# Blocks of the next stage cut into four pieces and issued between the short products of a DeltaNet sample chunk

## The chip, the cores and the metric

The kernel runs on one core of a Trainium2 chip, in one launch. The metric is the device time of one execution in microseconds; less is better. TensorE (PE) multiplies into eight PSUM banks, VectorE (DVE) and ScalarE (ACT) empty them, GpSimd (POOL) works on SBUF alone, and SyncE (SP) issues the DMAs. Engines run their own instruction lists and meet at semaphores. TensorE's granted clock (PEclk in the profile) is shown as a share of 2.4 GHz: 1.00 is 2.4 GHz, 0.50 is 1.2 GHz.

## The reference

One step of a decoder layer over 272 prompt tokens (16 meta tokens and 256) and 8 sample sequences of 4 tokens. The part that matters here is the gated DeltaNet mixer, for each of 8 heads in chunk form:

```
v_new = value - kcd @ S                               # old state read
o     = (q * exp(G)) @ S + qk @ v_new                 # outputs
S_new = S * exp(GL) + (k * exp(GL - G)).T @ v_new     # state update
```

The prompt has one state per head, each sample sequence its own (8 sequences by 8 heads by 128x128). After it come a GLA mixer, the merge, and a mixture of 32 small experts. Every input column goes through `p = h @ w_in`, of which the GLA queries are four column blocks of 128.

## The kernel before

The 304 tokens stand in three chunks of 128, 128 and 48; the third holds the last 16 prompt tokens and the 32 sample tokens. The program is five stages (`front`, `delta`, `gla`, `merge`, `experts`) with a barrier of all engines between them. The change is in the third chunk (c = 2) of `delta`, and each engine's order there is written out by hand; nothing schedules it.

A **block** (`block_of_slot`, lines 269 to 279) is one 128-column block of the input projection for all 304 tokens: 24 products on all 128 rows of the array, three for each of eight k-blocks (weights and activations are split in a high and a low part), collected in one PSUM bank. `delta` computes four such blocks for `gla`, and ACT moves each to `QK` (line 1006).

TensorE's list for the sample chunk, lines 1280 to 1315, is: `old_states` and `old_values` (old states read), `values` (L1210, new values), `rows` (L1262 and L1264, the new values copied by a product to the partitions that the row updates need), `updates(r)` (L1274; r = 0 to 3 stands for two heads each; four groups g, each of four products with 4 rows of the array, from partitions 32g to 32g+3, into bank g), the eight outputs (L1297, 112 rows) and the prompt's state update (L1302, 16 rows) behind `updates(0)`, then block 0, and blocks 1 to 3 behind `updates(1)` to `updates(3)`, each block whole. An fp32 product with these operands appears in the trace as two instructions, so a group is 8 rows of the trace and `updates(r)` 32; a block's products are one each.

DVE empties each update bank into the sample states: for r = 0 and 1 the states were multiplied by their decay on ACT before (`decay`, L991) and DVE adds one 128x512 product (L1104); for r = 2 and 3 DVE does decay and add in four smaller instructions for each group (L1109). `prompt_state` (L1078 and L1079) is the prompt's state. SP stores two heads after each r (L884) and the prompt's state last (L886); the next stage's first loads (L1361, L1362) wait until all of these stores have landed.

Of the kernel before, what the change touches and what calls it, by code (L numbers as in the profile page):

```python
# [25 lines left out]
ACT = mybir.ActivationFunctionType  # L26
# [3 lines left out]
KB = D // 128  # L30
# [34 lines left out]
def units(n):  # L65

    return sum(3 if N_VB <= k < N_Z or k >= N_WO else 2 for k in range(n))
# [41 lines left out]
class Core:  # L109
# [156 lines left out]
    def arrived(self, pe, n):  # L266
        pe.wait_ge(self.ring_in[n % SLOTS], 16 * (n // SLOTS + 1))

    def block_of_slot(self, pe, n, q, b, HI, xh=None, xl=None):

        xh, xl = xh or (lambda j: self.hH[:, j, :]), xl or (lambda j: self.hL[:, j, :])
        pe.wait_ge(self.w_lo, n + 1)
        h, lo = (w.rearrange("p (j c) -> p j c", j=KB) for w in (HI[n % 3], self.LOW[:, n % SLOTS, :]))
        c = slice(128 * q, 128 * q + 128)
        for j in range(KB):
            self.nc.tensor.matmul(self.psum[b][:, 0:NT], h[:, j, c], xh(j), start=(j == 0), stop=False)  # L276
            self.nc.tensor.matmul(self.psum[b][:, 0:NT], h[:, j, c], xl(j), start=False, stop=False)  # L277
            ins = self.nc.tensor.matmul(self.psum[b][:, 0:NT], lo[:, j, c], xh(j), start=False, stop=(j == KB - 1))  # L278
        ins.then_inc(self.unit_done, 1)

    def first_block(self, pe, HI, arriving):

# [544 lines left out]
def delta(k):  # L827
# [16 lines left out]
    OLD = [[buf[hh][bB], buf[hh][bB2]] for hh in range(2)]  # L844
    QK = k.carve(0, 8 * NT, 8, NT)
    blocks_before = units(N_QB)

    def both(hh):

# [94 lines left out]
    def _(act):  # L944
        for c in range(3):
# [30 lines left out]
            if c < 2:  # L976
                for k in range(3):
                    for hh in range(2):
                        w, b0 = buf[hh], 4 * hh
                        act.wait_ge(s["lz_done"], 6 * c + 2 * k + hh + 1)  # L980
                        nc.scalar.activation(w[bD0], bank4(b0 + 2, l), ACT.Copy).then_inc(s["x_ready"], 1)
            else:
                for hh in range(2):
                    act.wait_ge(s["old_done"], hh + 1)
                    nc.scalar.activation(OLD[hh][0], bank4(4 * hh + 2), ACT.Copy).then_inc(s["old0_ready"], 1)

                def decay(h):

                    for b in range(8):
                        st = sample_state(h)[:, b, :]  # L990
                        ins = nc.scalar.activation(st, st, ACT.Copy, scale=egl3[:, 1 + b, h:h + 1])  # L991
                    ins.then_inc(s["decayed"], 1)
                for hh in range(2):
                    decay(hh)
                    act.wait_ge(s["r_ready"], 3 + hh)
                    nc.scalar.activation(buf[hh][bDT][64:64 + l, :, :], bank4(4 * hh)[64:64 + l], ACT.Copy).then_inc(s["qs_ready"], 1)
                for hh in range(2):
                    act.wait_ge(s["row0_done"], hh + 1)
                    nc.scalar.activation(VR[hh][0], bank4(4 * hh + 3), ACT.Copy).then_inc(s["row0_ready"], 1)
                decay(2)  # L1000
                decay(3)
                act.wait_ge(s["o_done"], 5)
                nc.scalar.activation(oaT[:, :, 256:NT], psum[6][:, 0:384].rearrange("p (h t) -> p h t", h=8), ACT.Copy).then_inc(s["oT_ready"], 1)
                for b in range(4):
                    act.wait_ge(unit_done, blocks_before + b + 1)
                    nc.scalar.activation(QK[:, b, :], psum[4 + b][:, 0:NT], ACT.Copy, scale=128 ** -0.5).then_inc(s["qk_ready"], 1)
                    if b == 1:
                        core.high_part(act, N_QB + 2, core.HQ, core.HQ[0])
            if c < 2:
                for hh in range(2):  # L1010
                    i, b0 = 2 * c + hh, 4 * hh
# [5 lines left out]
    def _(dve):  # L1017
        link = Chain(dve, s["dve_c"])
        for c in range(3):
# [50 lines left out]
            def prompt_state(hh):  # L1070
                hs = slice(4 * hh, 4 * hh + 4)
                dve.wait_ge(s["ds_done"], 2 * c + hh + 1)
                d = bank4(4 * hh + 3 if c < 2 else 5 + 2 * hh, 128)
                if c == 0:
                    nc.vector.tensor_copy(S[:, hs, :], d).then_inc(s["s_ready"], 1)
                else:
                    e = egl[:, 1, hs] if c == 1 else egl3[:, 0, hs]
                    link(nc.vector.tensor_tensor(S[:, hs, :], S[:, hs, :], bc_last(e, 128), ALU.mult))  # L1078
                    nc.vector.tensor_tensor(S[:, hs, :], S[:, hs, :], d, ALU.add).then_inc(s["s_ready"], 1)  # L1079
            if c < 2:  # L1080
                for hh in range(2):
                    if c:
                        residual(hh)
                    new_values(hh)
                    prompt_state(hh)
            else:
                for hh in range(2):
                    dve.wait_ge(s["old_done"], hh + 1)
                    nc.vector.tensor_copy(OLD[hh][1], bank4(4 * hh + 3)).then_inc(s["old1_ready"], 1)
                residual(0)  # L1090
                residual(1)
                new_values(0)
                new_values(1)
                for hh in range(2):
                    dve.wait_ge(s["row1_done"], hh + 1)
                    nc.vector.tensor_copy(VR[hh][1], bank4(4 * hh)).then_inc(s["row1_ready"], 1)
                for r in range(4):
                    if r < 2:
                        dve.wait_ge(s["decayed"], 2 * r + 2)
                    for g in range(4):  # L1100
                        dve.wait_ge(s["su_done"], 4 * r + g + 1)
                        if r < 2:
                            st = SA[:, 2 * r:2 * r + 2, g::4, :]
# [12 lines left out]
    @block.tensor  # L1116
    def _(pe):
# [5 lines left out]
        for c in range(3):  # L1123
# [110 lines left out]
            else:  # L1234
# [31 lines left out]
                def updates(r):  # L1266
# [10 lines left out]
                def next_block(b):  # L1277

                    core.block_of_slot(pe, N_QB + b // 2, b % 2, 4 + b, [core.HQ[b // 2]] * 3)
# [12 lines left out]
                updates(0)  # L1292
                pe.wait_ge(s["at_ready"], 6)
                o = psum[6][:, 0:384].rearrange("p (h t) -> p h t", h=8)
                for h in range(8):
                    hh, q = divmod(h, 4)
                    ins = mm(o[:, h, :], buf[hh][bDT][0:112, q, :], buf[hh][bAT][0:112, q, 0:l], start=True, stop=True)  # L1297
                ins.then_inc(s["o_done"], 1)
                pe.wait_ge(s["row0_ready"], 2)
                for hh in range(2):  # L1300
                    for h in range(4):
                        ins = mm(bank4(5 + 2 * hh)[:, h, :], Kd[0:TAIL, 2, 4 * hh + h, :], buf[hh][bDT][0:TAIL, h, :], start=True, stop=True)  # L1302
                    ins.then_inc(s["ds_done"], 1)
                pe.wait_ge(s["row1_ready"], 2)
                next_block(0)
                updates(1)
                pe.wait_ge(s["s_ready"], 5)
                next_block(1)
# [1136 lines left out]
```

## Time and profile before

| | us |
|---|---|
| median of 3 runs | 930.96 (925.15 to 933.14) |
| profiled execution, its own time | 929.58 |
| its span, first to last instruction | 927.9 |
| PE busy in the span | 860.5 (93%) |
| mean granted clock | 0.939 |
| sample chunk, `values` to the next stage's first product | 276.26 to 330.43 |

Times in the profile are counted from the span's start. A row of the timeline is a run of like instructions; the space between the starts of two rows that follow each other is what the first run took on its engine, since a product's own duration reaches into the next one's. "4*128" is the part of the array that a product uses: 4 rows, 128 columns.

### The profile page before, as it was taken

How to read it: one execution, taken by the hardware profiler on the slowest of the kernel's cores; microseconds unless marked ns; L12 is line 12 of the kernel's file. 1: busy time of each engine (PE TensorE's matmuls, PEld its weight loads, DVE VectorE, ACT ScalarE, POOL GpSimd, SP SyncE). 2: the span in 40 equal slices, each digit the busy share in tenths (PEclk: the TensorE clock that was granted, in tenths of full speed). 3: DMA queues.
4: the chain of work that ended last, by engine and by line, in shares of the span. 5: the costliest groups of instructions: out<-in, count | busy, mean ns of one | idle time of the engine just before them, and what ended most of it. 6: DMA issues, size and time to landing. Idle time of an engine off the chain costs nothing. (4 is left out here: it accounts for less than half of the span.)

```text
span 927.9 us, 16207 instructions
## 1 busy us (share of the span) xinstructions
PE 860.5 (93%) x6828; PEld 715.9 (77%) x6828; DVE 410.2 (44%) x691; ACT 303.3 (33%) x604; POOL 212.3 (23%) x241
## 2 busy tenths in 40 slices
PE   8999988989799989999789999997999999999984
PEld 6988877989777979675589999996996565666451
DVE  4688874545433432155666331662352222222223
ACT  6685464232142135232564444333101100110003
POOL 8511307474300110000553005656000000000000
PEclk7999999999865799999699999999989999999998
DMA  8933107000001369502745454441478999999991
GB/s 232 300 119 112 43 1 197 1 1 1 1 8 46 91 206 321 181 6 91 237 141 167 152 171 148 166 152 46 140 320 369 422 420 420 421 420 420 420 399 58
DMA packets 98021, 175.51 MB, mean 189 GB/s; under 512 B 9076, under 2 KB 84436, under 8 KB 85605
## 3 DMA queue, kind: packets, MB, share of 16 engines
q1 hardware_dynamic: 97944, 174.42, 52.3%
q8 instruction: 56, 0.92, 0.4%
q14 instruction: 21, 0.17, 0.1%
HBM read 163.13 MB, written 10.95 MB: 188 GB/s over the span
## 5 line engine op out<-in xcount | busy, mean ns | idle before, releaser
L276 PE MATMUL ps<-rounded,rounded 128*128 128x304 f32 x632 | 200.5, 317 | 5.6 <-ACT arena L1790 2.8
L278 PE MATMUL ps<-rounded,rounded 128*128 128x304 f32 x632 | 195.4, 309 | 0.0
L277 PE MATMUL ps<-hL,rounded 128*128 128x304 f32 x504 | 156.6, 311 | 0.0
L276 PEld LDWEIGHTS ps<-rounded,rounded 128*128 128x128 f32 x632 | 123.4, 195 | 17.6 <-issue 12.3
L278 PEld LDWEIGHTS ps<-rounded,rounded 128*128 128x128 f32 x632 | 123.4, 195 | 0.0
L264 DVE TENSOR_TENSOR rounded<-ring,rounded 128x2048 fp32r<-128x2048 f32 x33 | 76.9, 2331 | 58.7 <-ACT rounded L258 58.3
L264 POOL TENSOR_TENSOR rounded<-ring,rounded 128x2048 fp32r<-128x2048 f32 x15 | 68.8, 4590 | 146.8 <-ACT rounded L258 146.6
L277 PEld LDWEIGHTS ps<-hL,rounded 128*128 128x128 f32 x504 | 99.6, 198 | 0.4 <-issue 0.2
L258 ACT ACTIVATE rounded<-ring 128x2048 fp32r<-128x2048 f32 x48 | 91.4, 1910 | 19.1 <-PE ps L278 16.2
L1130 PE MATMUL ps<-arena 128*128 128x128 f32 (+1 forms) x576 | 64.7, 277 | 1.6 <-DVE arena L1035 1.1
L1130 PEld LDWEIGHTS ps<-arena 128*128 128x128 f32 (+1 forms) x576 | 62.2, 192 | 3.2 <-DVE arena L1035 1.9
L2239 DVE TENSOR_TENSOR arena<-arena,ps 128x512 f32<-128x512 f32 (+1 forms) x48 | 32.9, 685 | 60.2 <-PE ps L2370 60.2
L2315 PEld LDWEIGHTS ps<-arena 128*128 128x128 f32 x384 | 44.0, 192 | 5.9 <-issue 5.9
L2370 PE MATMUL ps<-oaT,arena 128*128 128x512 f32 (+1 forms) x96 | 47.8, 620 | 0.7 <-ACT oaT L2119 0.7
L2315 PE MATMUL ps<-arena 128*128 128x128 f32 x384 | 46.0, 277 | 0.0
L665 DVE SCALAR_TENSOR_TENSOR arena<-arena,small 128x328 f32<-128x328 f32 x72 | 43.7, 607 | 2.6
L277 PE MATMUL ps<-rounded,rounded 128*128 128x304 f32 x128 | 38.6, 301 | 0.0
L2292 PEld LDWEIGHTS ps<-masks 128*128 128x128 f32 x284 | 35.1, 199 | 4.2 <-issue 4.2
L2292 PE MATMUL ps<-masks 128*128 128x128 f32 x284 | 36.8, 285 | 0.3 <-PEq L1976 0.3
L2210 DVE TENSOR_TENSOR arena<-ps,small 128x512 f32<-128x512 f32 x16 | 11.1, 691 | 58.4 <-PE ps L2315 58.4
L2370 PEld LDWEIGHTS ps<-oaT,arena 128*128 128x128 f32 (+1 forms) x96 | 12.9, 166 | 29.3 <-issue 14.9
L1760 POOL TENSOR_TENSOR arena<-oaT 128x304 f32<-128x304 f32 x8 | 11.9, 1502 | 102.4 <-POOLq L1697 100.0
(404 smaller groups left out, 1564.3 us busy)
## 6 DMA issues: line engine op xcount, KB each, us to landing
ring<-in_w_in SPq DMA_DIRECT2D x36, 1024.0 KB, 7.2
ring<-in_expert_w_gate SPq DMA_DIRECT2D x16, 1024.0 KB, 20.9
ring<-in_expert_w_up SPq DMA_DIRECT2D x16, 1024.0 KB, 16.0
ring<-in_expert_w_down SPq DMA_DIRECT2D x16, 1024.0 KB, 24.0
arena<-in_expert_w_down SPq DMA_DIRECT2D x12, 1024.0 KB, 21.2
arena<-in_expert_w_gate SPq DMA_DIRECT2D x12, 1024.0 KB, 21.6
arena<-in_expert_w_up SPq DMA_DIRECT2D x12, 1024.0 KB, 24.4
ring<-in_w_proj_a SPq DMA_DIRECT2D x4, 1024.0 KB, 4.8
```

Of the source, the lines that this page charges most:

```text
L258: self.nc.scalar.activation(HI[n % 3] if home is None else home, self.ring[:, n % SLOTS, :], ACT.Copy).then_inc(self.w_hi, 1)
L264: on.tensor_tensor(self.LOW[:, n % SLOTS, :], self.ring[:, n % SLOTS, :], HI[n % 3] if home is None else home, ALU.subtract).then_inc(self ...
L276: self.nc.tensor.matmul(self.psum[b][:, 0:NT], h[:, j, c], xh(j), start=(j == 0), stop=False)
L277: self.nc.tensor.matmul(self.psum[b][:, 0:NT], h[:, j, c], xl(j), start=False, stop=False)
L278: ins = self.nc.tensor.matmul(self.psum[b][:, 0:NT], lo[:, j, c], xh(j), start=False, stop=(j == KB - 1))
L665: ins = nc.vector.scalar_tensor_tensor(o, x[:, r:XW - 3 + r], cw[:, r, b:b + 1], o, ALU.mult, ALU.add)
L1130: ins = mm(bank4(b, l)[0:l, h, :], lhs[0:l, h, 0:l], rhs[0:l, h, 0:l], start=True, stop=True)
L1760: nc.gpsimd.tensor_tensor(SQ[h % 2][:, 0, :], oaT[:, h, :], oaT[:, h, :], ALU.mult).then_inc(s["sq_ready"], 1)
L2239: V.tensor_tensor(x, x, psum[6 + u % 2][0:L[c], :], ALU.add).then_inc(s["y_added"], 1)
L2292: mm(o, ident, ident, start=True, stop=True)
L2315: ins = mm(o, XN[:, c, ch], P[i % 2][:, c, :], start=(c == 0), stop=(c == 2))
L2370: mm(psum[6 + u % 2][0:L[c], :], PT[i % 2][:, T0[c]:T0[c] + L[c]], OG[:, 512 * half:512 * half + 512], start=True, stop=True).then_inc(s[" ...
```

## The change

A block can be issued in pieces: `block_part` takes a range of k-blocks, and four pieces of six products make a block. Block 0 stands in pieces between `values` and `rows`; blocks 1 to 3 stand in pieces behind each group of `updates(0)`, `updates(1)` and `updates(2)`. The outputs stand two behind each group of `updates(1)`, in bank 5 instead of 6. The prompt's update is cut in two halves, behind r = 1 and r = 2. Blocks use banks 6, 4, 6, 4. ACT decays the heads of r = 2 as well, so that DVE has one instruction a group for three r. The prompt's second half is added on DVE after r = 3.

```diff
-    def block_of_slot(self, pe, n, q, b, HI, xh=None, xl=None):
+    def block_part(self, pe, n, q, b, HI, js, xh=None, xl=None):
...
-        for j in range(KB):
+        for j in js:
...
@@ scalar
+                block_out(0)
                 decay(2)
                 decay(3)
                 act.wait_ge(s["o_done"], 5)
-                nc.scalar.activation(oaT[:, :, 256:NT], psum[6]...
-                for b in range(4):
-                    act.wait_ge(unit_done, blocks_before + b + 1)
...
+                nc.scalar.activation(oaT[:, :, 256:NT], psum[5]...
+                block_out(1)
+                decay(4)
+                decay(5)
+                block_out(2)
+                core.high_part(act, N_QB + 2, core.HQ, core.HQ[0])
+                block_out(3)
@@ vector
-                    if r < 2:
+                    if r < 3:
                         dve.wait_ge(s["decayed"], 2 * r + 2)
...
-                    if r == 0:
+                    if r == 1:
                         prompt_state(0)
-                        prompt_state(1)
+                prompt_state(1)
@@ tensor
+                        if between is not None:
+                            between(2 * g)
+                            between(2 * g + 1)
+                        if beside is not None:
+                            part(beside, g)
...
+                part(0, 0)
                 values(0)
+                part(0, 1)
                 values(1)
+                part(0, 2)
                 rows(0)
+                part(0, 3)
                 rows(1)
                 pe.wait_ge(s["kr0_in"], 16 * 8)
                 pe.wait_ge(s["row0_ready"], 1)
-                pe.wait_ge(s["row1_ready"], 1)
-                updates(0)
+                pe.wait_ge(s["row1_ready"], 2)
+                updates(0, 1)
...
+                pe.wait_ge(s["qk_ready"], 1)
+                updates(1, 2, outputs)
+                prompt_update(0)
+                pe.wait_ge(s["qk_ready"], 2)
                 pe.wait_ge(s["kr1_in"], 16 * 8)
-                updates(2)
+                updates(2, 3)
                 pe.wait_ge(s["oT_ready"], 5)
-                next_block(2)
-                updates(3)
-                pe.wait_ge(s["s_ready"], 6)
-                next_block(3)
+                prompt_update(1)
+                updates(3, None)
```

In the rows of order, a row is a product (or a run of like ones, as the program has them). `rounded_49` and `hL` are the activations' two parts, `rounded_51`, `rounded_52` and `rounded_50` the weights'. Line numbers of the changed kernel are its own: its L277 to L279 are the block's products, L1276 and L1278 `rows`, L1288 `updates`, L1303 the outputs, L1310 the prompt's update.

TensorE, from the last of the old values to the first update group, before:

```order
L1257 MATMUL ps<-arena,masks 112x512
L1210 MATMUL ps<-arena 48x128 x8
L1262 MATMUL ps<-arena,masks 128x512
L1264 MATMUL ps<-arena,masks 128x512
L1262 MATMUL ps<-arena,masks 128x512
L1264 MATMUL ps<-arena,masks 128x512
L1274 MATMUL ps<-arena 128x128 x16
```

and in the changed kernel the last part of it, from the first `rows` to the first group:

```order
L1278 MATMUL ps<-arena,masks 128x512
L277 MATMUL ps<-rounded_49,rounded_51 128x304
L278 MATMUL ps<-hL,rounded_51 128x304
L279 MATMUL ps<-rounded_49,rounded_50 128x304
L277 MATMUL ps<-rounded_49,rounded_51 128x304
L278 MATMUL ps<-hL,rounded_51 128x304
L279 MATMUL ps<-rounded_49,rounded_50 128x304
L1276 MATMUL ps<-arena,masks 128x512
L1278 MATMUL ps<-arena,masks 128x512
L1288 MATMUL ps<-arena 128x128 x4
```

A piece of six now stands ahead of each `values` and each `rows`; behind the last `rows` the first update group follows with nothing between, as before, but is four products and not sixteen.

TensorE in `updates(1)` of the changed kernel, one group and the next; before, L1274 stood sixteen in a row here:

```order
L1288 MATMUL ps<-arena 128x128 x4
L1303 MATMUL ps<-arena 128x48 x2
L277 MATMUL ps<-rounded_49,rounded_52 128x304
L278 MATMUL ps<-hL,rounded_52 128x304
L279 MATMUL ps<-rounded_49,rounded_50 128x304
L277 MATMUL ps<-rounded_49,rounded_52 128x304
L278 MATMUL ps<-hL,rounded_52 128x304
L279 MATMUL ps<-rounded_49,rounded_50 128x304
L1288 MATMUL ps<-arena 128x128 x4
L1303 MATMUL ps<-arena 128x48 x2
```

Between two groups of four update products there are now two outputs and six block products; in `updates(0)` and `updates(2)` the same without the outputs.

DVE at the end of the stage in the changed kernel, from the row updates of r = 0 and 1 on; before, all four prompt instructions stood behind r = 0 and L1109 ended the list with 32:

```order
L1118 TENSOR_TENSOR arena<-arena,ps 128x4x128 x8
L1092 TENSOR_TENSOR arena<-arena,small 128x512
L1093 TENSOR_TENSOR arena<-arena,ps 128x512
L1118 TENSOR_TENSOR ring<-ring,ps 128x4x128 x4
L1123 SCALAR_TENSOR_TENSOR ring<-ring,small,ps 128x128 x16
L1092 TENSOR_TENSOR arena<-arena,small 128x512
L1093 TENSOR_TENSOR arena<-arena,ps 128x512
```

The second half of the prompt's state is now DVE's last work in the stage, and SP's last store waits for it.

## Rows read from the trace of the kernel before

**Rows 1.** The page, busy time of each engine.
```profile
PE 860.5 (93%) x6828; PEld 715.9 (77%) x6828; DVE 410.2 (44%) x691; ACT 303.3 (33%) x604; POOL 212.3 (23%) x241
```
**Rows 2.** Stretches: start:end, us, busy us (instructions) of each engine, PEclk, DMA share, GB/s.
```profile
276.26:279.68 3.42, 2.93 (x19) 2.11 (x19) 2.65 (x4) 2.31 (x7) 0.00 (x0) 1.00 0.00 0
279.68:285.15 5.47, 5.47 (x8) 1.68 (x6) 0.69 (x1) 2.20 (x6) 0.00 (x0) 0.50 0.00 0
285.15:290.21 5.06, 5.06 (x34) 4.84 (x33) 2.76 (x4) 3.66 (x13) 0.00 (x0) 0.50 0.00 0
290.21:297.49 7.28, 7.28 (x33) 6.97 (x32) 2.07 (x3) 0.49 (x1) 0.00 (x0) 0.50 0.48 146
297.49:303.57 6.08, 6.08 (x25) 6.07 (x24) 1.38 (x2) 0.00 (x0) 0.00 (x0) 0.50 0.00 0
303.57:306.98 3.41, 3.41 (x37) 3.10 (x36) 1.96 (x4) 0.42 (x1) 0.00 (x0) 1.00 0.00 0
306.98:310.40 3.42, 3.42 (x16) 3.42 (x15) 0.52 (x1) 0.00 (x0) 0.00 (x0) 0.50 0.64 194
310.40:313.81 3.41, 3.41 (x38) 3.23 (x38) 1.02 (x4) 2.11 (x2) 0.00 (x0) 1.00 0.37 113
313.81:320.64 6.83, 6.83 (x30) 6.61 (x28) 3.20 (x13) 0.11 (x1) 4.55 (x1) 0.50 0.40 114
320.64:324.05 3.41, 3.41 (x37) 3.11 (x36) 1.91 (x8) 0.42 (x1) 0.00 (x0) 1.00 0.30 84
324.05:327.46 3.41, 3.41 (x16) 3.41 (x15) 2.32 (x9) 0.00 (x0) 0.00 (x0) 0.50 0.04 11
327.46:330.43 2.97, 1.40 (x11) 1.18 (x10) 0.00 (x0) 0.45 (x2) 0.04 (x1) 1.00 1.00 281
```
**Rows 3.** Timeline, TensorE in the sample chunk: start, us, instruction, count, idle before.
```profile
278.83 1.27 PE L1262 MATMUL ps<-arena,masks 48*128 48x512 f32 x2
279.89 1.91 PE L1264 MATMUL ps<-arena,masks 48*128 48x512 f32 x2
...
285.15 5.13 PE L1274 MATMUL ps<-arena 4*128 4x128 f32 x32
290.21 3.65 PE L1297 MATMUL ps<-arena 112*128 112x48 f32 x16
293.79 3.78 PE L1302 MATMUL ps<-arena 16*128 16x128 f32 x16
297.49 0.62 PE L276 MATMUL ps<-rounded,rounded 128*128 128x304 f32 x1
297.91 0.46 PE L277 MATMUL ps<-hL,rounded 128*128 128x304 f32 x1
...
303.76 2.82 PE L1274 MATMUL ps<-arena 4*128 4x128 f32 x32
306.51 0.41 PE L276 MATMUL ps<-rounded,rounded 128*128 128x304 f32 x1
```
**Rows 4.** Timeline, TensorE, narrow windows inside the run of L1302.
```profile
294.38 2.76 PE L1302 MATMUL ps<-arena 16*128 16x128 f32 x12
...
296.72 0.84 PE L1302 MATMUL ps<-arena 16*128 16x128 f32 x3
```
**Rows 5.** Timeline, DVE: row copy, prompt's state, last row updates.
```profile
285.25 0.69 DVE L1096 COPY arena<-ps 128x512 f32<-128x512 f32 x1 [2.72 <-PE ps L1264]
295.89 0.69 DVE L1078 TENSOR_TENSOR arena<-arena,small 128x512 f32<-128x512 f32 x1 [4.89 <-PE ps L1302]
322.14 4.22 DVE L1109 SCALAR_TENSOR_TENSOR ring<-ring,small,ps 128x128 f32<-128x128 f32 x16 [5.14 <-PE ps L1274]
```
**Rows 6.** Timeline, SP's last store and TensorE at the next stage's start.
```profile
327.44 1.36 SPq L886 DMA_DIRECT2D out_sd_p<-arena  x1
...
330.43 0.38 PE L276 MATMUL ps<-rounded,rounded 128*128 128x304 f32 x1 [1.57 <-PEq L1319]
335.01 1.12 PE L1562 MATMUL ps<-arena,lrT 17*128 17x512 f32 x2 [1.01 <-DMA arena<-in_gla_gate_bias]
```

More of the change, by code:

```diff
@@ L267, in arrived @@
         pe.wait_ge(self.ring_in[n % SLOTS], 16 * (n // SLOTS + 1))
-    def block_of_slot(self, pe, n, q, b, HI, xh=None, xl=None):
+    def block_part(self, pe, n, q, b, HI, js, xh=None, xl=None):
         xh, xl = xh or (lambda j: self.hH[:, j, :]), xl or (lambda j: self.hL[:, j, :])
-        pe.wait_ge(self.w_lo, n + 1)
+        if js[0] == 0:
+            pe.wait_ge(self.w_lo, n + 1)
         h, lo = (w.rearrange("p (j c) -> p j c", j=KB) for w in (HI[n % 3], self.LOW[:, n % SLOTS, :]))
         c = slice(128 * q, 128 * q + 128)
-        for j in range(KB):
+        for j in js:
             self.nc.tensor.matmul(self.psum[b][:, 0:NT], h[:, j, c], xh(j), start=(j == 0), stop=False)
@@ L278, in block_of_slot @@
             ins = self.nc.tensor.matmul(self.psum[b][:, 0:NT], lo[:, j, c], xh(j), start=False, stop=(j == KB - 1))
-        ins.then_inc(self.unit_done, 1)
+        if js[-1] == KB - 1:
+            ins.then_inc(self.unit_done, 1)
+    def block_of_slot(self, pe, n, q, b, HI, xh=None, xl=None):
+        self.block_part(pe, n, q, b, HI, range(KB), xh, xl)
     def first_block(self, pe, HI, arriving):
@@ L846, in delta @@
     blocks_before = units(N_QB)
+    BB = (6, 4, 6, 4)
     def both(hh):
@@ L999, in _, with block_out @@
                     nc.scalar.activation(VR[hh][0], bank4(4 * hh + 3), ACT.Copy).then_inc(s["row0_ready"], 1)
+                def block_out(b):
+                    act.wait_ge(unit_done, blocks_before + b + 1)
+                    nc.scalar.activation(QK[:, b, :], psum[BB[b]][:, 0:NT], ACT.Copy, scale=128 ** -0.5).then_inc(s["qk_ready"], 1)
+                block_out(0)
                 decay(2)
@@ L1002, in _ @@
                 act.wait_ge(s["o_done"], 5)
-                nc.scalar.activation(oaT[:, :, 256:NT], psum[6][:, 0:384].rearrange("p (h t) -> p h t", h=8), ACT.Copy).then_inc(s["oT_ready"], 1)
-                for b in range(4):
-                    act.wait_ge(unit_done, blocks_before + b + 1)
-                    nc.scalar.activation(QK[:, b, :], psum[4 + b][:, 0:NT], ACT.Copy, scale=128 ** -0.5).then_inc(s["qk_ready"], 1)
-                    if b == 1:
-                        core.high_part(act, N_QB + 2, core.HQ, core.HQ[0])
+                nc.scalar.activation(oaT[:, :, 256:NT], psum[5][:, 0:384].rearrange("p (h t) -> p h t", h=8), ACT.Copy).then_inc(s["oT_ready"], 1)
+                block_out(1)
[4 more added lines that the diff above has]
+                block_out(3)
             if c < 2:
@@ L1072, in prompt_state @@
                 dve.wait_ge(s["ds_done"], 2 * c + hh + 1)
-                d = bank4(4 * hh + 3 if c < 2 else 5 + 2 * hh, 128)
+                d = bank4(4 * hh + 3 if c < 2 else 7 - 2 * hh, 128)
                 if c == 0:
@@ L1101, in _ @@
                         dve.wait_ge(s["su_done"], 4 * r + g + 1)
-                        if r < 2:
-                            st = SA[:, 2 * r:2 * r + 2, g::4, :]
+                        if r < 3:
+                            st = (SA if r < 2 else SB)[:, 2 * (r % 2):2 * (r % 2) + 2, g::4, :]
                             ins = nc.vector.tensor_tensor(st, st, psum[g][:, :].rearrange("p (h x v) -> p h x v", h=2, x=2), ALU.add)
@@ L1264, in rows, with updates @@
                     mm(psum[4 * hh][:, :], ROWS[1], buf[hh][bDT][0:l, :, :], start=True, stop=True).then_inc(s["row1_done"], 1)
-                def updates(r):
+                def updates(r, beside, between=None):
                     hh = r // 2
@@ L1275, in updates, with part, outputs, prompt_update @@
                         ins.then_inc(s["su_done"], 1)
-                def next_block(b):
-                    core.block_of_slot(pe, N_QB + b // 2, b % 2, 4 + b, [core.HQ[b // 2]] * 3)
+                        if between is not None:
[3 more added lines that the diff above has]
+                            part(beside, g)
+                def part(b, g):
+                    core.block_part(pe, N_QB + b // 2, b % 2, BB[b], [core.HQ[b // 2]] * 3, range(2 * g, 2 * g + 2))
+                def outputs(h):
+                    hh, q = divmod(h, 4)
+                    ins = mm(psum[5][:, 48 * h:48 * h + 48], buf[hh][bDT][0:112, q, :], buf[hh][bAT][0:112, q, 0:l], start=True, stop=True)
+                    if h == 7:
+                        ins.then_inc(s["o_done"], 1)
+                def prompt_update(hh):
+                    for h in range(4):
+                        ins = mm(bank4(7 - 2 * hh)[:, h, :], Kd[0:TAIL, 2, 4 * hh + h, :], buf[hh][bDT][0:TAIL, h, :], start=True, stop=True)
+                    ins.then_inc(s["ds_done"], 1)
                 pe.wait_ge(s["sa_in"], 16 * 8)
@@ L1290, in _ @@
                 pe.wait_ge(s["row0_ready"], 1)
-                pe.wait_ge(s["row1_ready"], 1)
-                updates(0)
+                pe.wait_ge(s["row1_ready"], 2)
+                updates(0, 1)
                 pe.wait_ge(s["at_ready"], 6)
[L1294 to L1298, printed above, removed]
-                pe.wait_ge(s["row0_ready"], 2)
[L1300 to L1308, printed above, removed]
+                pe.wait_ge(s["row0_ready"], 2)
+                pe.wait_ge(s["qk_ready"], 1)
+                updates(1, 2, outputs)
+                prompt_update(0)
+                pe.wait_ge(s["qk_ready"], 2)
                 pe.wait_ge(s["kr1_in"], 16 * 8)
-                updates(2)
+                updates(2, 3)
                 pe.wait_ge(s["oT_ready"], 5)
-                next_block(2)
-                updates(3)
-                pe.wait_ge(s["s_ready"], 6)
-                next_block(3)
+                prompt_update(1)
+                updates(3, None)
     ctx.close()
```

## The prediction

> **What bounds the kernel now.** I began with the page: TensorE is busy for 93% of the span [rows 1], so the kernel's time is TensorE's time, stage by stage, and a change in one stage moves what comes behind it by as much. Next, the stretches of the sample chunk [rows 2]. The reader is to see two things there. From 279.68 to 327.46 TensorE has no pause (busy equals length in every row), so no wait is left to fill. And the granted clock changes: 0.50 (1.2 GHz) from 279.68 to 303.57, then four rises to 1.00 and three falls. Beside the timeline [rows 3], each rise stands in or at the end of a whole block: 303.57 is 6.08 us after block 0 began, 310.40 is 3.9 us after block 1 began at 306.51. Each fall stands behind updates on 4 rows of the array: these fill 303.76 to 306.51 and the clock is low from 306.98. It was low as well through 279.68 to 297.49, with TensorE always busy, but with products on 4, 16, 48 and 112 rows (the last ones only 48 columns long). So what the clock follows here is not pauses but long runs of full products.
>
> **The price of a group that stands alone.** Today 32 update instructions take 5.06 us at 1.2 GHz, 0.158 each, and 2.75 us at 2.4 GHz [rows 3]. Those of neighbouring g use different rows of the array. The row next to it for instructions that all use the same rows is L1302: two of the sixteen take 293.79 to 294.38, eleven take 294.38 to 296.72, three take 296.72 to 297.49, when another kind follows [rows 3, 4]. The eleven give 0.213 each; the first two lose 0.16 at their entry, the last three 0.13 at their exit. A group behind which a block product on all rows must come has no neighbour to run beside. Its bounds are 8 x 0.158 = 1.27 us and 8 x 0.213 = 1.70 us, entry and exit apart. I take 1.70, since the changed order makes a group just what the run of L1302 is, one run on the same rows; the lower end stays in the range. The Trainium skill, "TensorE: Matmul & The Clock Gate", Part 3, says that a weight load passes running products only when their row groups differ, and that products keep their order; by that it would be the upper price too, and the change takes away an overlap that was there. The sum does not need it.
>
> A piece of six block products at 1.2 GHz is 6 x 0.254 = 1.52 us: block 0 runs from 297.49 to 303.76, and its second product starts 0.42 after the first, 0.17 more than the pace, so (6.27 - 0.17) / 24 = 0.254 [rows 3]. Its exit has no row; I take 0.10, near the 0.13 of L1302, with bounds of 0 and 0.35. One round of group and piece at 1.2 GHz is then 1.70 + 1.52 + 0.16 + 0.13 + 0.17 + 0.10 = 3.78 us. Today the same work in long runs is 5.06 / 4 + 6.27 / 4 = 2.83 us at 1.2 GHz, so each of twelve rounds costs 0.95 us more before any change of the clock.
>
> **The sum, step by step.**
> - Head, to the first update. Today 276.26 to 285.15 = 8.89 us. Four pieces come in, at 2.4 GHz, since the clock is 1.00 there [rows 2] and pieces are full products: 6 x 0.14 = 0.84 each (eleven take 1.40 in the last stretch of [rows 2], a little less), and about 0.37 of entries and exits, between half and all of the 0.56 at 1.2 GHz: +4.9. With pieces between them `rows` should keep the clock, 1.06 for a pair [rows 3], four pairs 4.2 instead of 278.83 to 285.15 = 6.3: -2.1. The pause ahead of the second `values`, 0.49 (2.93 busy of 3.42, [rows 2]), is covered by a piece: -0.5. Head 11.2 us, end 287.45.
> - The wait that is added: `updates(0)` waits for the second row copy on DVE, because block 1 writes bank 4, which it reads. Today that copy runs beside the updates, 0.69 us [rows 5]; now it stands on the path with about 0.08 at each end: +0.85. Everything on TensorE is behind it. Updates start at 288.3.
> - The clock. Behind the last piece of block 0 come 2.1 us of `rows`, 0.85 us of wait and a group of 4-row products, some 3.9 us without a full product; after 2.75 us of updates it fell today. So it falls there, or within the first round. Once low, it sees no more than six full products at a time, 1.7 us, where the runs that brought a rise were 6.1 and 3.9 us. So it stays at 1.2 GHz to the end of the stage.
> - Updates with blocks 1 to 3: 12 rounds x 3.78 = 45.4. Outputs: 290.21 to 293.79 = 3.6 [rows 3], at the same clock as today. Prompt's update in two halves: 2 x (1.70 + 0.29) = 4.0, today 3.70. `updates(3)` in one run: 5.1. Together 58.1 us, less 1.5 for what still runs at 2.4 GHz at first (0 to 3). End at 344.9; today block 3 ends at 328.9.
> - Tail. Today a block covers DVE's last updates. Now the last four small instructions (4.22 / 16 x 4 = 1.05), then the prompt's second half, two instructions of 0.7, and about 0.2 of signals [rows 5], and only then SP's last store. From that store to the next stage's first product it is 327.44 to 330.43 = 3.0 [rows 6]. Tail 5.6: the next stage begins at 350.5 instead of 330.43, +20.1.
> - Next stage. It begins at 1.2 GHz: its first block takes 306.51 to 311.59 or 297.49 to 303.76 (5.1 or 6.3) instead of 3.4, +1.7 to +2.9; the 1.01 us for which it waits today for the gate weights [rows 6] lies under that. +0.7.
>
> What costs nothing: block 0's move to SBUF now stands ahead of two decays on ACT, and these are needed only by DVE's part of `updates(1)`, 15 us later. TensorE's two waits for such moves (0.42 us each) lie behind a run of rows or behind the prompt's update. The two decays that ACT gains (about 4.9 us) end some 20 us ahead of `updates(3)`, which needs what DVE makes of them. DVE saves 4 x (1.05 - 0.69) us in r = 2, where it is not waited for. If the clock held, these covers would shrink to some 6 us and still be enough.
>
> The sum is +20.8 on the profiled execution's 929.58: 950.4 us. The runs' median is 930.96, 1.4 above it; I take half of that: **951 us**.
>
> **Rivals.**
> 1. The clock is given back for one round of updates and block: it falls later than I think, or rises in between. For it: pieces are half of each round, which no stretch of today's shows. Against it: the runs above. At 2.4 GHz a round is about half, 2.0 to 2.1, so each four rounds save 6.7 us: 944 with one such stretch (chance 0.09), 938 with two (0.06).
> 2. The overlap of groups survives a block piece, so that a group is 1.27 with no entry or exit: 12 x 0.72 = 8.6 less, 942. For it: today's rows show it; against it: a block product takes all rows. Chance 0.07.
> 3. The other side: the clock heeds pauses alone. TensorE's longest pause ahead of the tail is 0.85 us, so all would run at 2.4 GHz: 12 x 2.07 + 1.9 + 2.1 + 2.8 = 31.6 us from 288.3, with the tail 325.5, or 4.9 earlier than today, less 0.7 to 1.7 in the next stage: 926, not slower. It decides if 279.68 to 303.57 was low for another reason than its products; that stretch of 24 us without pause at 0.50 [rows 2] speaks against it. The same page of the Trainium skill, "Why this matters for your kernels", tells to keep TensorE busy without long idle gaps, and by that alone it would come out so; this trace does not agree, with 5.47 busy of 5.47 us at 0.50. Chance 0.05.
>
> **How the numbers follow.** My forecast has 0.70; 0.03 is left for what I do not see. The other exits (0 to 0.35, 12 times), the start at 2.4 GHz (0 to 3 us) and the spread of today's runs, 925.15 to 933.14, put its own range at 946 to 957. Down to 941 the range takes in rival 2 and the first form of rival 1. One per cent, about what tells this kernel from no change, is 9.3 us, so slower begins at 940.3: forecast, rival 2 and the first form of rival 1 make 0.86. The second form of rival 1, rival 3 and a little of the unseen are within 1%: 0.12. Faster would need 2.4 GHz throughout and more than that gives: 0.02.
>
> **What would show it.** In the profile after: PEclk 1.00 to about 286 to 290, then 0.50 to beyond 345 in one stretch; L1288 in twelve lone groups of eight instructions, each about 2.0 us from its first start to the next block product; a TensorE wait of about 0.8 us ahead of the first group, on DVE; 5 to 6 us between the last update and the next stage; that stage's first product near 350. I am wrong if PEclk shows 1.00 between 290 and 340, or if a lone group takes less than 1.5 us.

## The result and the profile after

| | before | after |
|---|---|---|
| median of 4 runs, us | 929.81 (925.15 to 933.14) | **947.83** (946.46 to 950.78) |
| profiled execution: span, us | 927.9 | 945.9 |
| sample chunk, its first product to the next stage's first, us | 276.26 to 330.43 = 54.17 | 274.41 to 347.00 = 72.59 |
| next stage, first product to first gate product, us | 330.43 to 335.01 = 4.58 | 347.00 to 352.72 = 5.72 |

The changed kernel is slower: ratio 1.0225, interval 1.0177 to 1.0273. The median before is 929.81 and not 930.96, because a fourth run of 928.65 is in it. The page after, the rows that answer to [rows 1] and the clock:

```profile
PE 875.6 (93%) x6828; PEld 728.3 (77%) x6828; DVE 408.8 (43%) x679; ACT 307.5 (33%) x620; POOL 212.8 (22%) x241
...
PEclk7999999999785559999699999999989999999998
```

The same 6828 products keep TensorE busy for 15.1 us longer. The three digits of 5 are slices 13 to 15 of 945.9 / 40 = 23.65 us each, 283.8 to 354.7: the sample chunk. The stretches of that chunk, for [rows 2] (start:end, length, busy time of each engine, PEclk, DMA share, GB/s):

```profile
274.41:285.58 11.17, 10.29 (x51) 6.46 (x49) 4.12 (x6) 5.11 (x16) 0.00 (x0) 1.00 0.00 0
285.58:287.05 1.47, 1.47 (x11) 1.35 (x12) 0.24 (x1) 1.47 (x7) 0.00 (x0) 1.00 0.02 6
287.05:347.00 59.95, 55.05 (x224) 48.67 (x223) 14.91 (x32) 10.42 (x31) 4.57 (x2) 0.50 0.22 66
347.00:351.91 4.91, 4.91 (x19) 4.91 (x20) 2.29 (x1) 1.89 (x1) 0.90 (x1) 0.50 0.60 173
```

The clock is 1.00 through the head and for 1.47 us of the first round, and from 287.05 it is 0.50 to the end of the stage and 4.91 us into the next. Of the 59.95 us in the third row TensorE is busy for 55.05; the rest is the pause at the stage's end. So for 55 us TensorE was fully busy, a third of it with full products (12 x 1.52 us), and had 1.2 GHz. TensorE's timeline, for [rows 3] (start, us, line and kind, part of the array, count, idle before):

```profile
285.58 1.12 PE L1288 MATMUL ps<-arena 4*128 4x128 f32 x8 [0.88 <-DVE arena L1110]
286.63 0.41 PE L277 MATMUL ps<-rounded,rounded 128*128 128x304 f32 x1
...
288.12 2.07 PE L1288 MATMUL ps<-arena 4*128 4x128 f32 x8
290.12 0.62 PE L277 MATMUL ps<-rounded,rounded 128*128 128x304 f32 x1
...
291.94 2.07 PE L1288 MATMUL ps<-arena 4*128 4x128 f32 x8
...
335.26 2.07 PE L1310 MATMUL ps<-arena 16*128 16x128 f32 x8
337.13 4.97 PE L1288 MATMUL ps<-arena 4*128 4x128 f32 x32
347.00 0.59 PE L277 MATMUL ps<-rounded,rounded 128*128 128x304 f32 x1 [4.90 <-PEq L1343]
```

A lone group of eight update instructions takes 288.12 to 290.12 = 2.00 us, its round 288.12 to 291.94 = 3.82. The last updates, 32 in one run, take 4.97 us at the same clock, 1.24 for a group. One microsecond inside a lone group and one inside that run show why (the first number in brackets counts TensorE's instructions):

```profile
288.70:289.70 1.00, 1.00 (x6) 1.00 (x6) 0.00 (x0) 0.75 (x3) 0.00 (x0) 0.50 0.00 0
338.20:339.20 1.00, 1.00 (x10) 1.00 (x11) 0.12 (x1) 0.00 (x0) 0.00 (x0) 0.50 0.67 192
```

Six instructions against ten, at one clock. In the lone group each starts 0.21 us or more behind the one before it; in the middle of the run two groups' instructions start in pairs, 0.05 us apart or less. The added wait stands in the first row of the timeline, 0.88 us. At the end TensorE waits 4.90 us for the stage's barrier. DVE's and SP's rows there, for [rows 5, 6]:

```profile
284.74 0.69 DVE L1110 COPY arena<-ps 128x512 f32<-128x512 f32 x1 [2.24 <-PE ps L1278]
...
339.08 4.22 DVE L1123 SCALAR_TENSOR_TENSOR ring<-ring,small,ps 128x128 f32<-128x128 f32 x16 [4.84 <-PE ps L1288]
...
343.94 0.69 DVE L1093 TENSOR_TENSOR arena<-arena,ps 128x512 f32<-128x512 f32 x1
```

```profile
334.26 10.06 SPq L891 DMA_DIRECT2D out_sd_s<-ring  x4
344.65 1.09 SPq L893 DMA_DIRECT2D out_sd_p<-arena  x1
```

DVE's last small update ends at 343.30, the prompt's state at 344.63; SP's last store is issued from 344.65 to 345.74, and the next stage starts 1.26 us behind that.

### The profile page after: what moved, and what is told of

It is laid out like the page before. It is cut to its first block and busy times, and to the rows that moved or that the text cites. A ratio compares the mean times of both kernels' runs of the same rounds, so it can differ in the third digit from the quotient of the medians.

```text
span 945.9 us, 16210 instructions
## 1 busy us (share of the span) xinstructions
PE 875.6 (93%) x6828; PEld 728.3 (77%) x6828; DVE 408.8 (43%) x679; ACT 307.5 (33%) x620; POOL 212.8 (22%) x241
## 5 line engine op out<-in xcount | busy, mean ns | idle before, releaser
L277 PE MATMUL ps<-rounded,rounded 128*128 128x304 f32 x632 | 203.2, 322 | 8.9 <-PEq L1343 4.9
L279 PE MATMUL ps<-rounded,rounded 128*128 128x304 f32 x632 | 196.2, 311 | 0.0
L277 PEld LDWEIGHTS ps<-rounded,rounded 128*128 128x128 f32 x632 | 123.7, 196 | 23.3 <-issue 17.7
L279 PEld LDWEIGHTS ps<-rounded,rounded 128*128 128x128 f32 x632 | 124.1, 196 | 0.0
L264 DVE TENSOR_TENSOR rounded<-ring,rounded 128x2048 fp32r<-128x2048 f32 x33 | 76.8, 2328 | 58.1 <-ACT rounded L258 57.5
```

Source lines behind the costliest of these rows:

```text
L264: on.tensor_tensor(self.LOW[:, n % SLOTS, :], self.ring[:, n % SLOTS, :], HI[n % 3] if home is None else home, ALU.subtract).then_inc(self ...
```

## The experiments

Theory A is the prediction's: the short pieces cost the clock, the overlap of neighbouring groups, and the cover of the stage's end. Line numbers below are each kernel's own. Ratios are to the kernel before, run on the same chip between the others; its median was 929.65 us (921.65 to 937.33, 19 runs) for whole blocks and for useless products between the pieces, and 931.11 (923.44 to 937.27, 26 runs) for the other ratios. These spreads are wide, and the clock has a part in them: of the 26 runs the fastest had a mean granted clock of 0.944 and the slowest 0.931, and with the same products ahead of it the chunk begins at 272.2 in one profile and at 276.6 in another. A verdict below therefore rests on rows of the stage first, and on the whole time second. Differences to the change are taken between medians (its own is 947.83).

### Whole blocks again

```diff
-                updates(0, 1)
+                updates(0, None)
+                whole(1)
...
-                updates(1, 2, outputs)
+                updates(1, None)
+                for h in range(8):
+                    outputs(h)
+                whole(2)
...
-                updates(2, 3)
+                updates(2, None)
+                whole(3)
```

`whole(b)` issues the four pieces of a block one behind the other. The head, the banks and the waits of the change stay.

> Blocks 1 to 3 whole, each behind its four update groups; the outputs in one run ahead of block 2; all else as in the changed kernel (block 0 in pieces in the head, same tail). Theory A (groups of updates that stand alone lose their overlap, and no run of full products is long enough to bring the clock back): updates(0) to (2) take 5.1 us each at 1.2 GHz or 2.8 at 2.4 instead of four times 2.0, the clock rises in each block, in sum 18 to 24 us less than the changed kernel: 924 to 930 us. Rival B (what costs is the waits and the uncovered tail, the pieces are only so many more switches): nine switches fewer at 0.56 us, 5 us less: 943 us, with the clock at 1.2 GHz throughout as before.

Measured: 930.18 us (10 runs), ratio 1.0016 (0.9975 to 1.0056). TensorE's timeline:

```profile
285.70 2.79 PE L1288 MATMUL ps<-arena 4*128 4x128 f32 x32 [0.88 <-DVE arena L1110]
...
293.48 2.82 PE L1288 MATMUL ps<-arena 4*128 4x128 f32 x32
...
304.09 3.63 PE L1288 MATMUL ps<-arena 4*128 4x128 f32 x32
...
323.36 0.59 PE L277 MATMUL ps<-rounded,rounded 128*128 128x304 f32 x1 [5.36 <-PEq L1353]
```

and two of its stretches:

```profile
288.59:292.01 3.42, 3.42 (x15) 3.42 (x16) 0.83 (x2) 0.99 (x4) 0.00 (x0) 0.50 0.54 162
292.01:298.83 6.82, 6.82 (x65) 6.52 (x65) 2.48 (x4) 0.58 (x2) 0.00 (x0) 1.00 0.34 104
```

The order alone is worth 947.83 - 930.18 = 17.7 us, a little less than A's 18 to 24. The chunk takes 274.52 to 323.36 = 48.84 us. The clock falls at 288.59, behind the first run of updates, but comes back at 292.01 inside block 1, as it did before. The wait of 0.88 us and the uncovered end (5.36 us here) are still there, so these two were not the main loss, and rival B (943, with the clock at 1.2 GHz throughout) is out.

### Useless full products between the pieces

```diff
                         if beside is not None:
                             part(beside, g)
+                            if r == 2:
+                                pe.wait_ge(s["s_ready"], 5)
+                            filler(3, 5 if r == 0 else 7)
+
+                def filler(n, bank):
+                    for _ in range(n):
+                        mm(psum[bank][:, 384:512], ident, ident, start=True, stop=True)
...
+                filler(4, 5)
                 pe.wait_ge(s["kr0_in"], 16 * 8)
```

> The changed kernel with work added that is of no use: three 128x128x128 fp32 products on all 128 rows behind each of the twelve block pieces, and four in the wait ahead of the first update group. 40 products, 0.43 us each at 1.2 GHz, 0.21 at 2.4. Theory A: with them full products make up most of each round, the clock stays at 2.4 GHz, a round takes 2.1 + 0.65 = 2.8 us instead of 3.8, and the kernel gets 10 to 16 us FASTER than the changed one: 932 to 938 us. Rival B (the clock is not what makes the rounds slow): 36 x 0.43 + 0.8 us are added, some 15 us slower: 962 us or, where the clock rises but did not matter, no faster than 948.

Measured: 935.25 us (927.91 to 938.93, 10 runs), ratio 1.0045 (1.0005 to 1.0085): 40 products more, and 12.6 us less than the change. TensorE's timeline (a filler product shows as two rows):

```profile
283.50 1.15 PE L1288 MATMUL ps<-arena 4*128 4x128 f32 x8
...
285.51 0.83 PE L1302 MATMUL ps<-masks 128*128 128x128 f32 x6
286.27 1.15 PE L1288 MATMUL ps<-arena 4*128 4x128 f32 x8
```

and its clock:

```profile
283.50:322.42 38.92, 38.92 (x298) 36.03 (x299) 10.38 (x17) 11.72 (x34) 4.53 (x1) 1.00 0.25 75
```

The same lone groups and the same pieces now run at 2.4 GHz for all twelve rounds. A round takes 283.50 to 286.27 = 2.77, of which 0.76 is filler: 2.01 for what took 3.82. So the clock is worth 1.8 us in each round that the change ran at 1.2 GHz, some 20 us in eleven of them, more than the whole loss. The filler in the rounds gives back 12 x 0.76 = 9.1 of it; the four products in the wait cost next to nothing, 1.1 us where 0.88 was idle. What the clock follows here is full products, not pauses: in the rounds TensorE was as busy without the filler. The filler products have 128 rows and 128 columns; no run tells which of the two counts. From the first update to the next stage it is 46.07 us (283.50 to 329.57) instead of 61.42.

### Full products in the wait alone

```diff
+                def filler(n):
+                    for _ in range(n):
+                        mm(psum[5][:, 384:512], ident, ident, start=True, stop=True)
...
+                filler(4)
                 pe.wait_ge(s["kr0_in"], 16 * 8)
```

> The change with four useless full products (fp32, 128x128 by 128) in the 0.88 us wait ahead of the first group, and none in the rounds. Theory A (the rounds themselves can't hold the clock: half of each is 4-row products): the clock still falls, within the first four rounds, and then stays at 1.2 GHz to the end of the stage; each round before the fall saves 3.8 - 2.1 = 1.7 us, so 2 to 6 us less than the change: 942 to 946. Rival B (it was the pause of 0.88 us that lost the clock, and the rounds would have kept it): 2.4 GHz throughout, 12 rounds of about 2.1, 926 to 930.

Measured: 948.73 us (946.65 to 950.23, 4 runs), ratio 1.0165 (1.0108 to 1.0221). Its stretches:

```profile
286.86:297.55 10.69, 10.69 (x74) 9.26 (x73) 3.44 (x5) 4.82 (x17) 0.00 (x0) 1.00 0.05 15
297.55:342.87 45.32, 40.44 (x170) 36.17 (x169) 12.40 (x28) 8.02 (x22) 4.56 (x2) 0.50 0.28 84
```

The wait was not what lost the clock for good: with it filled the clock stays through the first four rounds, falls at 297.55, in the fifth, all the same, and stays low. That is what A says, but for one round (it expected the fall within the first four), and rival B (926 to 930) is out. But the time that I expected, 942 to 946, did not come. The chunk is shorter by 6.3 us (276.62 to 342.87 = 66.25, against 72.59), of which the chunk's later start takes back 2.2. At the next stage this kernel is 4.1 us ahead of the change (342.87 against 347.00), and it loses that later. The largest piece goes in the one long stretch at 1.2 GHz of a later stage, of the change and of this kernel:

```profile
454.30:474.78 20.48, 12.70 (x41) 8.02 (x37) 14.28 (x23) 8.51 (x8) 8.78 (x6) 0.50 0.75 243
```

```profile
447.74:475.05 27.31, 19.95 (x71) 14.43 (x71) 18.48 (x30) 9.34 (x10) 10.28 (x6) 0.50 0.64 199
```

The low stretch is 27.31 us long instead of 20.48, at the same part of the program; the same products are 4.0 us ahead of the change's in front of it (447.74 against 451.72) and 1.0 behind it (475.40 against 476.38), and the last product of all is 2.3 us later. That is one profile of each; that it is so in every execution is not shown.

### Pieces twice as large

```diff
-                        if between is not None:
-                            between(2 * g)
-                            between(2 * g + 1)
-                        if beside is not None:
-                            part(beside, g)
+                        if g % 2 == 0:
+                            continue
+                        if between is not None:
+                            for h in range(2 * g - 2, 2 * g + 2):
+                                between(h)
+                        if beside is not None:
+                            part(beside, g - 1)
+                            part(beside, g)
```

> The change with its pieces doubled: 12 products behind every second group instead of 6 behind each, outputs four at a time behind every second group; all else as in the change. Theory A without a rise of the clock: a pair of groups on neighbouring rows 2.53 + 0.35, a double piece 3.05 + 0.27, 6.2 us instead of two rounds of 3.82, six times 1.44 = 8.6 less: 939. Theory A with the clock: 12 full products in a row at 1.2 GHz are 3.05 us, near the 3.9 us of block 1 that brought a rise before, so I expect 2.4 GHz in some of the rounds and 928 to 937. Rival C (neighbouring groups do not overlap, only the entries and exits are saved, the clock stays low): 6 times 0.53 = 3.2 less, 944 to 945.

Measured: 937.15 us (927.74 to 940.83, 10 runs), ratio 1.0035 (0.9996 to 1.0074), 10.7 less than the change. TensorE's timeline:

```profile
291.62 3.09 PE L1288 MATMUL ps<-arena 4*128 4x128 f32 x16
294.64 0.62 PE L277 MATMUL ps<-rounded,rounded 128*128 128x304 f32 x1
...
297.81 1.71 PE L1288 MATMUL ps<-arena 4*128 4x128 f32 x16
```

and four stretches:

```profile
290.73:297.56 6.83, 6.83 (x32) 6.30 (x31) 1.38 (x2) 0.92 (x4) 0.00 (x0) 0.50 0.20 60
297.56:300.97 3.41, 3.41 (x30) 3.12 (x30) 1.28 (x2) 0.00 (x0) 0.00 (x0) 1.00 0.64 192
300.97:311.21 10.24, 10.24 (x46) 9.43 (x44) 1.37 (x2) 3.04 (x11) 0.00 (x0) 0.50 0.34 102
311.21:314.62 3.41, 3.41 (x31) 3.26 (x31) 2.16 (x4) 3.41 (x11) 0.00 (x0) 1.00 0.03 5
```

Two neighbouring groups take 291.62 to 294.64 = 3.02 us at 1.2 GHz, where two lone ones take 4.00, and a double round 6.19, as expected. Twelve full products in a row also bring the clock back twice, where six in a row did not in the change's profile; each time it is lost again, at 300.97 and 314.62. In time this is A at its edge: 937.15 lies just above the 928 to 937 expected with the clock, and two of the ten runs, at a mean clock of 0.947 and 0.949, took 928.29 and 927.74. Rival C (944 to 945) is out: without overlap a pair would have taken 2 x 1.70 us and the two switches, 3.7.

### The overlap of groups by itself

```diff
                         if beside is not None:
                             part(beside, g)
+                        elif g < 3:
+                            mm(psum[7][0:128, 0:8], ident, ident[:, 0:8], start=True, stop=True)
```

Three small products on all rows of the array, 8 columns each, between the groups of `updates(3)`, which the change leaves in one run.

> The changed kernel with three short products on all rows (128x128 by 8 columns) put between the four groups of updates(3), which ran as one run of 32 in 4.97 us at 1.2 GHz. Theory A: a group alone takes 8 x 0.213 us and its entry and exit whatever stands between: the run takes 4 x 1.7 + 3 x (0.3 + the product) = 8 to 8.6 us. Rival C (lone groups are slow because of the block products or of waits for DVE): 5.0 + 3 x 0.2 = about 5.6 us. The time moves by 3 us at most.

Measured: 953.86 us (one run). TensorE's timeline:

```profile
337.91 1.91 PE L1288 MATMUL ps<-arena 4*128 4x128 f32 x8
339.75 0.59 PE L1296 MATMUL ps<-masks 128*128 128x8 f32 x2
340.28 2.07 PE L1288 MATMUL ps<-arena 4*128 4x128 f32 x8
...
345.33 2.07 PE L1288 MATMUL ps<-arena 4*128 4x128 f32 x8
352.25 0.59 PE L277 MATMUL ps<-rounded,rounded 128*128 128x304 f32 x1 [4.84 <-PEq L1350]
```

From the run's first update to the next stage it is 14.34 us instead of 9.87: 4.47 for three products of 8 columns. A group takes 2.00 (340.28 to 342.28, the next separator) as soon as another kind stands on each side, and a separator 0.53. So a group loses its overlap to a product of 8 columns as much as to a block piece, as A says, and rival C (5.6 us) is out. The whole run of groups and separators, 337.91 to 347.33, is 9.4 us, near 1 us longer than A expected; the separators cost more than thought. The time of this one run is 6.0 us above the change's median, where 3 at most were expected: 4.5 of it is this run of updates, the rest is not explained.

### The prompt's second half earlier

```diff
-                    if r == 1:
-                        prompt_state(0)
-                prompt_state(1)
+                    if r in (1, 2):
+                        prompt_state(r - 1)
```

> DVE adds the second half of the prompt's state behind r = 2 instead of r = 3; nothing else changes. Theory A (the tail is DVE's last work and SP's last store in a row): from the last update's start on TensorE to the next stage's first product 1.4 us less. Rival D (the stores of the last two heads set the end of the stage): no change of that distance.

Measured: 947.01 us (one run); the run of the last updates begins at 336.68, the next stage at 346.53, 9.85 us later (9.87 in the change). SP's queue in this kernel:

```profile
342.88 1.00 SPq L891 DMA_DIRECT2D out_sd_s<-ring  x2
343.92 1.36 SPq L893 DMA_DIRECT2D out_sd_p<-arena  x1
```

A is wrong here, by its 1.4 us; rival D, that the last two heads' stores set the end, is right. SP issues these two (342.88 to 343.88) behind the last small update and the prompt's store right behind them, and in the change the prompt's half on DVE lay beside these issues. So the prompt's store could begin only 0.28 us earlier (7.24 instead of 7.52 behind the run's start), and its issue took 1.36 instead of 1.09; why is open. In both kernels the next stage starts 1.25 to 1.26 us behind the end of that issue: the row of stores on SP's queue ends the stage.

### A block over the stage's end

```diff
-                updates(2, 3)
+                updates(2, None)
...
                 updates(3, None)
+                for g in range(4):
+                    part(3, g)
```

> The change with block 3 taken out of updates(2) and put whole behind updates(3), as before; blocks 0, 1 and 2 stay in pieces. Theory A: four rounds of 3.82 = 15.3 us become a run of 5.0 and a block of 5.1 to 6.3, 4.0 to 5.2 less; the tail of 4.9 us between the last update and the next stage falls to the 1.5 that stood there before behind block 3, 3.4 less; the block brings the clock back, so that the next stage's first block costs 1 to 2 us less. Sum 8.4 to 10.6 less than the change: 937 to 939.5. Rival B (the tail is set by SyncE's last store and the barrier, and a block does not cover it): 4 to 5 less only, 943 to 944.

Measured: 939.10 us (934.88 to 944.31, 10 runs), ratio 1.0079 (1.0042 to 1.0116), 8.7 less than the change. TensorE's timeline:

```profile
325.44 4.97 PE L1288 MATMUL ps<-arena 4*128 4x128 f32 x32
330.33 0.62 PE L277 MATMUL ps<-rounded,rounded 128*128 128x304 f32 x1
...
337.33 0.38 PE L277 MATMUL ps<-rounded,rounded 128*128 128x304 f32 x1 [1.58 <-PEq L1345]
```

The chunk takes 273.94 to 337.33 = 63.39, 9.2 less. The pause falls from 4.90 to 1.58 us: SP's stores lie under the block, and the next stage begins at 2.4 GHz (its first product takes 0.38 us, in the change 0.59). A's 937 to 939.5 came, and rival B (943 to 944) is out: the stores set the end of the stage, but a block covers them.

### Halves of blocks, and whole work at the end

```diff
                 rows(1)
+                half(1, 0)
                 pe.wait_ge(s["kr0_in"], 16 * 8)
...
+                updates(0, (0, 1))
+                half(1, 1)
+                updates(0, (2, 3))
...
+                half(2, 0)
+                updates(1, (0, 1))
+                half(2, 1)
+                updates(1, (2, 3))
...
+                for h in range(8):
+                    outputs(h)
...
+                prompt_update(0)
...
+                prompt_update(1)
...
+                updates(2, range(4))
+                updates(3, range(4))
+                half(3, 0)
+                half(3, 1)
```

`updates(r, groups)` takes its groups, `half(b, k)` issues 12 products; block 1 has bank 7, both prompt halves follow r = 1 on DVE.

> The head of the change is kept (block 0 in four pieces between values and rows). Blocks 1 and 2 stand in halves of 12 products, each ahead of two neighbouring groups; the first half of block 1 stands where TensorE waited 0.88 us for the second row copy. Outputs and both prompt updates follow in one run, then updates(2) and updates(3) without a pause, and block 3 whole as the cover of the tail. Theory A (the change lost the clock because only 6 full products at a time stand between lone groups, lost the overlap of neighbouring groups, and lost the cover of the tail): clock 1.00 through the halves, at 1.2 GHz for some 12 us at most around outputs, prompt updates and updates(2) and (3), then back within block 3; chunk 47 to 51 us instead of 72.6, time 922 to 928, a little under before. Rival B (each change from update to block and back costs by itself, so that 4 such rounds cost some 4 times 0.95 more than whole blocks): 932 to 935, slower than before.

Measured: **924.86 us** (922.94 to 925.78, 9 runs), ratio 0.992 (0.9887 to 0.9954): the fastest of all, and 0.8% faster than before. TensorE's timeline:

```profile
287.88 1.71 PE L1288 MATMUL ps<-arena 4*128 4x128 f32 x16
289.52 0.41 PE L277 MATMUL ps<-rounded,rounded 128*128 128x304 f32 x1
...
305.16 9.05 PE L1288 MATMUL ps<-arena 4*128 4x128 f32 x64
314.14 0.62 PE L277 MATMUL ps<-rounded,rounded 128*128 128x304 f32 x1
...
321.67 0.38 PE L277 MATMUL ps<-rounded,rounded 128*128 128x304 f32 x1 [1.57 <-PEq L1353]
```

and its stretches:

```profile
287.88:302.30 14.42, 14.42 (x120) 13.36 (x120) 5.14 (x8) 3.67 (x13) 0.00 (x0) 1.00 0.29 86
302.30:319.37 17.07, 17.07 (x99) 16.85 (x99) 9.73 (x24) 6.98 (x19) 4.52 (x1) 0.50 0.56 163
```

No wait stands in front of the first update, the clock is 1.00 from the head to 302.30, low only through the prompt's updates, the last 64 update instructions and most of block 3, and that block covers the stores. The chunk takes 275.80 to 321.67 = 45.87 us, 8.3 less than before and a little less than A's 47 to 51; 6.3 of it is seen in the median. Rival B (932 to 935) is out. So pieces as such were not the mistake. Several things change here at once (larger pieces, the filled wait, outputs and prompt updates in one run, the covered end); what each is worth by itself is told by the runs above only for the larger pieces, the wait and the cover.

## Why the prediction was right

It said 951 us, range 941 to 957, slower with 0.86; 947.83 was measured. Step by step:

- **Head and added wait**: predicted 12.05 us from the chunk's first product to the first update, measured 285.58 - 274.41 = 11.17. The clock held there, the wait was 0.88 (predicted 0.85). The four pieces cost about 0.5 less than thought, and the `rows` 0.3.
- **The clock**: predicted to fall by the first round and to stay low; it fell at 287.05 and stayed low for 64.86 us, into the next stage. The rows without a pause at 0.50 [rows 2] had told it. Filling the wait only moved the fall (to 297.55), and full products in the rounds did away with it until the last run of updates (322.42).
- **Lone group and piece**: 3.78 us predicted, 3.82 measured; 1.70 and the two switches gave 1.99 for the group, measured 2.00. The row that was used for it, L1302 on the same rows [rows 4], was the right neighbour. At one clock a group took 1.24 in a run of four, 1.51 in a pair and 2.00 alone. The Trainium skill, "TensorE: Matmul & The Clock Gate", Part 3, says that a weight load overlaps running products only when their row groups differ; these three times agree.
- **Updates, outputs and prompt together**: 285.58 to 342.1 (the end of 4.97 behind 337.13) = 56.5, predicted 58.1 - 1.5 = 56.6. What was said to cost nothing cost nothing: TensorE has no wait in this stretch.
- **Tail**: predicted 5.6, measured 342.1 to 347.00 = 4.9. The mechanism was mis-told in part: the prompt's half was counted in the row, but taking it out of the row changes nothing (9.85 against 9.87 us), since it lies beside SP's issues. And from the start of the last store's issue it is 2.35 us to the next stage, not the 3.0 of [rows 6].
- **Next stage**: +0.7 predicted; from its first product to the first V product it is 19.31 against 18.20, +1.1.
- **The 3.2 us too much**: 1.85 of it is that the chunk began at 274.41 and not 276.26. Of that, 1.36 has nothing to do with the change: the last products ahead of the chunk, the same ones, began that much earlier, as the clock rose 2.9 us earlier there in this execution. The other 0.49 is that a block's first product starts closer behind them than `values` did. Head and tail were 0.9 and 0.7 too high, the next stage 0.4 too low. The chunk's earlier start is chance and no merit or fault of the sum.

Rival 1 (the clock given back) and rival 3 (pauses alone) fell with the row of 59.95 us at 0.50; rival 2 (overlap survives a piece) fell with 2.00 us for each lone group. What carried the answer was reading the clock's rows beside the timeline: the same sum with 2.4 GHz throughout gave a gain (rival 3's 926).

## What to carry to other kernels

Before cutting a long product run into pieces, look in the trace for what stood behind each rise and fall of the granted clock: in this kernel pieces of 12 full products beside two update groups held it for 14.4 us in one order and brought it back twice in six rounds in another, and pieces of 6 beside a single group lost it and did not bring it back in the stage. Keep instructions that overlap by using different rows of the array beside each other, since a lone group paid 2.00 us instead of 1.24. And leave the last long piece of independent work for the stage's end, where it hides the stores (4.90 us of pause without it, 1.58 with it).

## What was not expected of the hardware

Useless work made the changed kernel faster: 40 full products more, 12.6 us less (947.83 to 935.25), though it stayed above the kernel before. And a gain of some microseconds in this stage did not always reach the end. The chunk with the wait filled was 6.3 us shorter than the change's, and the time was no less (948.73); the one with whole blocks was 5.3 us shorter than before (48.84 against 54.17), and the time was the same (930.18). Of that second gain 1.7 us go at once: the next stage begins at 1.2 GHz there and needs 323.36 to 329.67 = 6.31 us to its first gate product, against 4.58. Later, up to the program's last low stretch, its profile has 51.2 us at 1.2 GHz and the kernel before 37.5; that is where the rest goes, in one profile of each. Why these stretches became longer is open.
